# Two modulation chunks moved between the projection chunks, and the first norm's sums of squares placed between the four that stay

### What does this kernel compute?

```python
def rms_norm(x, g):
    x32 = x.astype(jnp.float32)
    y = x32 * lax.rsqrt(jnp.mean(x32 * x32, axis=-1, keepdims=True) + EPS)
    return (y * g.astype(jnp.float32)).astype(x.dtype)

def trunk_layer(x, c, lw, mix_fn):
    b, t, d = x.shape
    mod = (jax.nn.silu(c) @ lw['w_mod'] + lw['b_mod']).reshape(b, N_MOD, 1, d)   # w_mod is 1024 x 6144
    shift1, scale1, gate1 = mod[:, 0], mod[:, 1], mod[:, 2]
    shift2, scale2, gate2 = mod[:, 3], mod[:, 4], mod[:, 5]
    h = rms_norm(x, lw['norm1']) * (1 + scale1) + shift1
    q, k, v, logf, gates = project_in(h, lw['w_in'], lw['b_f'])   # h @ w_in; q, k, v are its first 3072 columns
    (o_sb, o_dil, o_fox), state = mix_fn(q, k, v, logf)           # three kinds of attention
    ...
    x = x + gate1 * (merged @ lw['w_o'])
    h2 = rms_norm(x, lw['norm2']) * (1 + scale2) + shift2
    x = x + gate2 * hier_moe(h2, ...)
```

### What was edited?

The first stage keeps four modulation chunks. The other eight and the six projection chunks go through the ring in the order of a list `MIXED`, unrolled, with two modulation chunks in a row in two places. The norm's sums of squares are put behind the first three modulation chunks on TensorE, its root ahead of the fourth chunk's copy on ScalarE, and the eight multiplies ahead of the fourth chunk's output on VectorE. A fold of a modulation chunk is now done behind the first tile of the next projection chunk. ScalarE's gain waits for its own semaphore step, since the multiplies are done before the gain is.

```diff
--- before.py
+++ after.py
@@ -117,7 +117,7 @@
     "routing": ("comb_ready", "rank_mm", "exp_id", "onehot_ready", "slots_mm", "slots_ready"),
     "rt_dve": ("rt_sub", "rt_d"),
     "rt_act": ("rt_exp", "rt_dexp"),
-    "c_steps": ("c_e", "c_silu", "c_t", "cT_ready"),
+    "c_steps": ("c_e", "c_silu", "c_t", "cT_ready", "gain_ready"),
     "f_steps": ("f_mm", "f_abs", "f_ln"),
     "xs_steps": ("xs_mm", "xs_part", "xs_fold"),
 }
@@ -434,6 +434,9 @@
 
 
         PV_STEPS = 6
+        MODS = 4
+        MIXED = [("z", 0), ("m", 4), ("z", 1), ("m", 5), ("m", 6), ("z", 2), ("m", 7),
+                 ("z", 3), ("m", 8), ("m", 9), ("z", 4), ("m", 10), ("z", 5), ("m", 11)]
         OVER_AT = [n // 2 if n % 2 == 0 else OVER - 1 - n // 2 for n in range(OVER)]
         FIRST = (0, 1)
         STICK = ((2, 3), (4, 5), (6, 7), (8,))
@@ -481,22 +484,20 @@
                              src.rearrange("(k p) n -> p k n", p=P)).then_inc(sem(f"ld_w{slot}"), 16)
 
             wm, wi, wo = I["w_mod"][0], I["w_in"][0], I["w_o"][0]
-            for c in range(6):
+            for c in range(MODS):
                 if c >= 3:
                     sp.wait_ge(sem("w_used"), c - 2)
                 chunk(c, c % 3, wm[:, 512 * c:512 * c + 512])
             sp.dma_start(wf_sb[:, :, :], wi[:, 3072:3078].rearrange("(k p) n -> p k n", p=P)).then_inc(sem("ld_f"), 16)
             sp.dma_start(bf_sb[:, :], I["b_f"].rearrange("l (n o) -> (l n) o", o=1)).then_inc(sem("ld_f"), 16)
 
-            for n in range(12):
-                if n < 3:
-                    sp.wait_ge(sem("w_used"), 4 + n)
-                elif n % 2:
-                    sp.wait_ge(sem("z_mm"), 4 * ((n - 3) // 2 + 1))
+            for t, (kind, c) in enumerate(MIXED):
+                if t < 3:
+                    sp.wait_ge(sem("w_used"), MODS - 2 + t)
                 else:
-                    sp.wait_ge(sem("w_used"), 6 + (n - 3) // 2 + 1)
-                c = n // 2
-                chunk(6 + n, n % 3, wm[:, 3072 + 512 * c:3584 + 512 * c] if n % 2 else wi[:, 512 * c:512 * c + 512])
+                    was, c0 = MIXED[t - 3]
+                    sp.wait_ge(sem("z_mm"), 4 * c0 + 4) if was == "z" else sp.wait_ge(sem("w_used"), c0 + 1)
+                chunk(MODS + t, (MODS + t) % 3, (wi if kind == "z" else wm)[:, 512 * c:512 * c + 512])
             k = 0
             for hh in range(2):
                 for g in range(3):
@@ -937,52 +938,52 @@
             pe.wait_ge(*done_at("cT_ready"))
             pe.wait_ge(sem("x_evA"), 4)
             pe.wait_ge(sem("x_evD"), 4)
-            for c in range(6):
+            for c in range(MODS):
                 if c >= 3:
                     pe.wait_ge(sem("mod_ev"), c - 2)
                 pe.wait_ge(sem(f"ld_w{c % 3}"), 16 * (c // 3 + 1))
                 mod_chunk(c % 3, c % 3)
                 if c:
                     pe.wait_ge(sem("mod_rows"), c)
-                    (mod_turn if c < 5 else mod_fold)((c - 1) % 3, (c - 1) % 3)
-            pe.wait_ge(sem("mod_rows"), 6)
-            mod_fold(2, 2)
-
-            def norm_sums(n):
-
-                for k in range(KD):
-                    pe.wait_ge(sem("sq"), KD * n + k + 1)
+                    mod_turn((c - 1) % 3, (c - 1) % 3)
+                for k in ((0, 1, 2), (3, 4, 5), (6, 7), ())[c]:
+                    pe.wait_ge(sem("sq"), k + 1)
                     last = mm_tokens(5, ones, hT[:, k, :], k == 0, k == KD - 1)
-                last.then_inc(sem("ss"), 1)
-
-            norm_sums(0)
-
+                    if k == KD - 1:
+                        last.then_inc(sem("ss"), 1)
+            pe.wait_ge(sem("mod_rows"), MODS)
+            mod_turn((MODS - 1) % 3, (MODS - 1) % 3)
 
             pe.wait_ge(sem("h_ready"), 2)
-            pe.wait_ge(sem("mod_ev"), 6)
-            def turn_modulation(i, u):
-                pe.wait_ge(sem("mod_rows"), i * 3 + (7 + u))
-                mod_fold(u, 4 + u)
-
-            with pe.Fori(0, 2) as i:
-                for v in range(6):
-                    slot, u = v % 3, v // 2
-                    pe.wait_ge(sem(f"ld_w{slot}"), i * 32 + (48 + 16 * (v // 3)))
-                    if v % 2:
-
-                        pe.wait_ge(sem("mod_ev"), i * 3 + (4 + u))
-                        mod_chunk(slot, 4 + u)
-                        continue
-                    for j in range(4):
-                        n = 4 * u + j
-                        pe.wait_ge(sem("z_ev"), i * 12 + max(0, n - 1))
-                        for k in range(KD):
-                            w = wring[:, slot, 512 * k + 128 * j:512 * k + 128 * j + 128]
-                            last = mm_tokens(2 * (n % 2), w, hT[:, k, :], k == 0, k == KD - 1)
-                        last.then_inc(sem("z_mm"), 1)
-                    if u:
-                        turn_modulation(i, u - 1)
-                turn_modulation(i, 2)
+            pe.wait_ge(sem("mod_ev"), MODS)
+
+            folds = []
+
+            def fold_late():
+                for c in folds:
+                    pe.wait_ge(sem("mod_rows"), c + 1)
+                    mod_fold(c % 3, 4 + c % 3)
+                folds.clear()
+
+            for t, (kind, c) in enumerate(MIXED):
+                slot = (MODS + t) % 3
+                pe.wait_ge(sem(f"ld_w{slot}"), 16 * ((MODS + t) // 3 + 1))
+                if kind == "m":
+                    pe.wait_ge(sem("mod_ev"), c - 2)
+                    mod_chunk(slot, 4 + c % 3)
+                    folds.append(c)
+                    continue
+                for j in range(4):
+                    n = 4 * c + j
+                    if n >= 2:
+                        pe.wait_ge(sem("z_ev"), n - 1)
+                    for k in range(KD):
+                        w = wring[:, slot, 512 * k + 128 * j:512 * k + 128 * j + 128]
+                        last = mm_tokens(2 * (n % 2), w, hT[:, k, :], k == 0, k == KD - 1)
+                    last.then_inc(sem("z_mm"), 1)
+                    if j == 0:
+                        fold_late()
+            fold_late()
 
 
             pe.wait_ge(sem("ld_f"), 32)
@@ -1523,6 +1524,7 @@
 
             def gain_and_shift(n, shift):
 
+                act.wait_ge(*done_at("gain_ready"))
                 for k in range(KD):
                     act.wait_ge(sem("x_normed"), KD * n + k + 1)
                     last = f(hT[:, k, 0:SEQ], hT[:, k, 0:SEQ], ACT.Identity, scale=gainA[:, k, 0:1],
@@ -1540,26 +1542,25 @@
             act.wait_ge(sem("x_evA"), 4)
             squares()
 
-            for c in range(6):
+            for c in range(MODS):
+                if c == MODS - 1:
+                    norm_root(0)
                 act.wait_ge(sem("w_used"), c + 1)
                 if c >= 3:
                     act.wait_ge(sem("mod_t"), c - 2)
                 A.copy(mod_rows[:, c % 3, :], banks[c % 3]).then_inc(sem("mod_rows"), 1)
-            norm_root(0)
             gain_and_shift(0, 0)
 
 
-            with act.Fori(0, 2) as i:
-                for n in range(12):
-                    act.wait_ge(sem("z_mm"), i * 12 + (n + 1))
-                    A.copy(zT[:, bass.ds(i * 12 + n, 1), :].rearrange("p o (a b) -> p (o a) b", a=2),
-                           halves(2 * (n % 2))).then_inc(sem("z_ev"), 1)
-                    if n % 4 == 3:
-
-                        u = n // 4
-                        act.wait_ge(sem("w_used"), i * 3 + (7 + u))
-                        act.wait_ge(sem("mod_t"), i * 3 + (4 + u))
-                        A.copy(mod_rows[:, u, :], banks[4 + u]).then_inc(sem("mod_rows"), 1)
+            for kind, c in MIXED:
+                if kind == "m":
+                    act.wait_ge(sem("w_used"), c + 1)
+                    act.wait_ge(sem("mod_t"), c - 2)
+                    A.copy(mod_rows[:, c % 3, :], banks[4 + c % 3]).then_inc(sem("mod_rows"), 1)
+                    continue
+                for n in range(4 * c, 4 * c + 4):
+                    act.wait_ge(sem("z_mm"), n + 1)
+                    A.copy(as_halves(zT[:, n, :]), halves(2 * (n % 2))).then_inc(sem("z_ev"), 1)
 
 
             act.wait_ge(*done_at("f_abs"))
@@ -1830,17 +1831,18 @@
             def gain(n, shift, norm):
 
                 bn = vecT[:, norm:norm + 8].unsqueeze(2).to_broadcast([P, KD, 9])
-                link(stt(gainA[:, :, :], modT[:, shift + 8:shift + 16, :], 1.0, bn, ALU.add, ALU.mult))
+                stt(gainA[:, :, :], modT[:, shift + 8:shift + 16, :], 1.0, bn, ALU.add, ALU.mult
+                    ).then_inc(sem("c_steps"), 1)
+                dve.wait_ge(*done_at("gain_ready"))
 
             def normed(n):
                 dve.wait_ge(sem("rs"), n + 1)
                 for k in range(KD):
                     tt(hT[:, k, :], xT[:, k, :], rstd[:, :], ALU.mult).then_inc(sem("x_normed"), 1)
+
+            def modulate(n, shift):
+
                 dve.wait_ge(sem("x_normed"), KD * (n + 1))
-
-            def modulate(n, shift):
-
-                normed(n)
```

(20 more changed lines are left out.)

### Where does the old version spend its time?

The page is one execution under the profiler, slowest core; times in us unless marked ns, Lnnn a source line. Parts: engine busy times, 40 slices in busy tenths (PEclk is TensorE's granted clock), DMA queues, the critical chain, the costliest instruction groups (busy, mean ns, idle before and its releaser), DMA issues.

```text
span 1468.5 us, 21249 instructions
## 1 busy us (share of the span) xinstructions
PE 1200.8 (82%) x7743; PEld 811.7 (55%) x7743; DVE 444.9 (30%) x1088; ACT 285.3 (19%) x613; POOL 228.3 (16%) x307
## 2 busy tenths in 40 slices
PE   4599999878899999968788888869994677677780
PEld 2277777556577777745555555547443444444440
DVE  4200000374322223234444434435356011111116
ACT  2200000142222222122222222213110111111112
POOL 1000000050011112200000000000000344444430
PEclk9799999998799999987899898879996688899895
DMA  8814332139534420099887989839312678788965
GB/s 305 300 38 171 138 115 104 31 117 311 200 123 167 145 88 31 31 302 304 293 267 244 292 288 310 274 138 368 110 47 101 220 288 313 301 312 327 389 254 194
DMA packets 112579, 306.55 MB, mean 209 GB/s; under 512 B 18710, under 2 KB 32815, under 8 KB 103216
## 3 DMA queue, kind: packets, MB, share of 16 engines
q1 hardware_dynamic: 95344, 251.93, 48.7%
q0 software_dynamic: 16576, 49.10, 9.1%
q10 hardware_dynamic: 576, 4.46, 0.9%
HBM read 304.35 MB, written 45.81 MB: 238 GB/s over the span
## 4 chain that ended last, share of the span: by engine, by line
PE 71%; DVE 9%; issue 8%; DMA 6%; SPq 3%; ACT 2%; POOL 0%; DVEq 0%; POOLq 0%; ACTq 0%
PE psum L891 59%; PE psum L1192 6%; DVE arena L1786 3%; DMA wring<-in_w_mod 2%; PE psum L1231 2%; DMA hT<-gate_tiles 2%; PE psum L1456 1%; SPq L531 1%; PE psum L1113 1%; DVE wring L1794 1%; DMA oT<-expert_in_rows,arena 1%; DVE arena L1794 1%; DVE xT L2169 1%; DVE arena L752 1%; SPq L589 1%
## 5 line engine op out<-in xcount | busy, mean ns | idle before, releaser
L891 PE MATMUL psum<-hT,wring 128*128 128x272 f32 x1216 | 291.9, 399 | 8.3 <-ACT hT L1508 8.3
L891 PEld LDWEIGHTS psum<-hT,wring 128*128 128x128 f32 x1216 | 231.4, 193 | 70.0 <-issue 22.2
L891 PE MATMUL psum<-wring,arena 128*8 128x128 f32 (+4 forms) x1136 | 150.6, 440 | 14.9 <-DMA wring<-in_w_mod 9.3
L891 PE MATMUL psum<-arena 128*8 128x128 f32 (+5 forms) x1424 | 153.0, 327 | 6.4 <-DVE arena L1786 3.5
L891 PE MATMUL psum<-wring,hT 128*64 128x256 f32 x512 | 74.1, 453 | 59.5 <-issue 59.5
L891 PEld LDWEIGHTS psum<-arena 128*8 128x8 f32 (+3 forms) x1424 | 83.4, 112 | 56.5 <-issue 40.5
L891 PEld LDWEIGHTS psum<-wring,arena 128*8 128x8 f32 (+3 forms) x1136 | 61.4, 115 | 82.2 <-issue 66.2
L891 PEld LDWEIGHTS psum<-wring,hT 128*64 128x64 f32 x512 | 44.6, 165 | 84.3 <-issue 72.4
L804 POOL TENSOR_SCALAR wring<-wring,arena 128x384 f32<-128x384 f32 (+6 forms) x32 | 45.7, 1428 | 253.6 <-DVE arena L2043 253.6
L1192 PE MATMUL psum<-small,arena 128*128 128x128 f32 x392 | 66.7, 327 | 14.4 <-DMA arena<-in_cache_kv 9.6
L1794 DVE SCALAR_TENSOR_TENSOR arena<-psum,arena 128x128 f32<-128x128 f32 x32 | 11.2, 351 | 222.2 <-ACT arena L1508 173.8
(11 more groups left out here) (243 smaller groups left out, 1368.5 us busy)
## 6 DMA issues: line engine op xcount, KB each, us to landing
arena<-in_cache_kv SPq DMA_DIRECT2D x128, 320.0 KB, 3.5
wring<-in_w_mod SPq DMA_DIRECT2D x12, 2048.0 KB, 12.4
arena<-in_w SPq DMA_DIRECT2D x24, 1024.0 KB
wring<-in_w SPq DMA_DIRECT2D x24, 1024.0 KB
xT<-in_cache_kv SPq DMA_DIRECT2D x64, 320.0 KB, 3.5
wring<-in_cache_kv SPq DMA_DIRECT2D x64, 320.0 KB, 3.5
out_dil_sample<-in_cache_dil SPq DMA_DIRECT2D x8, 2044.0 KB, 11.4
wring<-in_w_in SPq DMA_DIRECT2D x6, 2048.0 KB, 11.6
```

The costliest lines, as they stand in the source:

```text
L891: return T.matmul(out, lhsT, rhs, start=start, stop=stop, **k)
```

### How fast was the old version?

| | |
|---|---|
| time, median of 3 (us) | 1467.54 (1464.45 to 1474.27) |
| the profiled execution (us) | 1470.18, its span 1468.5 |
| mean granted TensorE clock | 0.893 |
| TensorE busy (us, share of the span) | 1200.8 (82%) |
| VectorE, ScalarE, GpSimd busy (us) | 444.9, 285.3, 228.3 |
| HBM, read and written (MB) | 304.35, 45.81 |
| chain that ended last: TensorE, VectorE, issue, DMA | 71%, 9%, 8%, 6% |

### Did it help?

The kernel now needs 0.51% more time.

The change made the kernel slower: 1475.53 us (median of 8, 1470.22 to 1480.18) against 1466.87 us, ratio 1.0051 with a 95% interval of 1.0029 to 1.0073. Forecast were 1461 us and a range of 1453 to 1468.

The account below looks back on a forecast made before the run. DMA bound up to 51 us, TensorE bound from the first projection matmul on; 19 us gained in front, less 5 moved work, 8 waits, 1 clock, plus 1 loop boundaries, about -6 us: 1461 us, range 1453 to 1468.

Parts of the forecast that it names:

- the two waits: Projection stage: third and fifth projection chunks load only after second and fourth; about 4 us idle twice, 8 us in all.
- the lower clock behind them: TensorE behind the two new waits in the projection stage: perhaps 1 to 2 us lost to a lower clock.
- the gain in front: First stage: sums between the chunks let the projection start near 53 us instead of 72.29, 19 us earlier.
- The root: Norm in the first stage: root ready near 40 us, after which VectorE multiplies eight times, to 46 us.
- the price of the moved work: Projection stage, TensorE full: two more modulation chunks at 2.6 us each, 5.2 us in all.
- the loop's boundaries: Projection stage: about 1 us won because the loop's boundaries are gone.
- the time of one load: Ring load of 2.1 MB: 5.4 us at 388 to 396 GB/s, with some 2 us before its data flow.
- the rest should shift along: Everything after the changed stage: moves with the earlier finish, with no cost term of its own.
- The way to slower that the forecast named: Projection stage: clock drops at both new waits, slowing a tile each, with loads nearer 11.6 us: 1469 us.
- The sum: Whole kernel: -19 + 5 + 8 + 1 - 1, about -6 us, so 1461 us.

### Why was the prediction wrong?

**The measured outcome and its cause.** The change costs 8.7 us (ratio 1.0051, 1.0029 to 1.0073). It starts the projection 17.5 us earlier, at 54.83 instead of 72.29 us, and gives back 19.3 us before the projection stage is over: 199.15 us from the first projection matmul to the forget gate's (the first one behind the projection) before, 218.42 us after. The largest part of that, 13.9 us, is two waits that the new order of the ring makes (5.72 and 5.09 us) and the slower tiles behind them (a tile is a quarter of a projection chunk; 8.99 and 9.29 us against 7.60, together 3.1 us). Shown by experiment: with only the order changed, so that no projection chunk has to load during a mere pair of modulation chunks, the kernel took 1459.94 us against the change's 1477.92 measured beside it, and was faster than before (ratio 0.9937, 0.9901 to 0.9973). The change is slower because of its order, not because two chunks were moved or the sums placed elsewhere.

**The failed steps.** The forecast put the two waits at 8 us and the lower clock behind them at 1 to 2; they measured 10.8 and 3.1 us in one trace, 10.5 and 5.8 in the other, and taking them away was worth 18 us. And it let everything behind the projection shift along at no cost, where the change lost another 4 to 7 us whose cause stays open.

**Right: the gain in front, nearly.** The forecast put the projection's start at 53 us, 19 earlier; measured were 54.83 and, in a second trace, 55.13. The root was ready when forecast, at 40.4 us. The multiplies started 2.7 us behind it, at 43.12, since VectorE does them behind the third chunk's output, and TensorE turns (transposes) the third chunk only after it has computed the fourth, whose data came at 40.11 us and not at 38.88 as forecast. The forecast had the work of each engine right and missed one place in VectorE's order. With the sums placed early and all else as before the projection started at 60.82 us and the kernel took 1460.6 us (ratio 0.9948, 0.9912 to 0.9984), so this half of the change pays by itself, though by less than the 13 us by which the projection stage ended earlier. With the two chunks moved in the change's order and the sums left behind the four chunks the kernel loses: 1479.83 us, ratio 1.0088 (1.0056 to 1.012).

**Right: the price of the moved work.** Two more modulation chunks in a full stage were put at 5.2 us. The stage grew by 19.3 us, of which waits and slow tiles are 13.9; 5.4 us are left. The 1 us that the forecast took off for the loop's boundaries does not show: with its loops unrolled the kernel before needed 198.0 us for the stage, against 198.1, 198.1 and 199.2 in three traces with them.

**Wrong in size: the two waits.** The forecast saw them and where they stand, at "about 4 us idle twice, 8 us in all". They are 10.8 us. What was mis-sized is the time of one load: 5.4 us of data and 2 us ahead of it, 7.4 us. The awaited load took 9.3 us (issued 119.50, used 128.76), the second one 8.6. Part of that could be read from the kernel before, where loads of this size with one other behind them took 7.8 to 8.4 us. The rest comes with the new order: the two modulation chunks that fill the wait also free their slots, and the next loads go out 1.9 and 3.6 us behind the awaited one. While it was on its way 0.84 MB of those others came in, 2.2 us at 388 GB/s; in the second wait the same reckoning gives 8.8 us at 301 GB/s, 2.65 MB, 0.55 MB too much, 1.4 us, and that wait is indeed the shorter one (5.09 us). Both are upper bounds of what the sharing cost. A load of 1.05 MB with none beside it took 5.2 us, 2.5 us more than its data at 388 GB/s; by that a chunk alone would take an estimated 7.9 us, and the sharing would be 1.3 and 0.7 us. The Trainium skill, page "DMA: Bandwidth & Descriptors", section "Anatomy of one DMA", gives about 2 us as the fixed cost of one DMA issued by GpSimd. The loads here are issued by the sync engine, and the trace has 2.5 us. That the sharing is the reason for the rest is worked out from bytes and times; no run held the later loads back, and in the order without waits two loads with only one other behind them took 9.1 and 9.2 us.

**Wrong in size: the clock.** The forecast allowed "perhaps 1 to 2 us of lower clock". The tiles behind the waits cost 3.1 us extra in the first trace (granted clock 0.84 and 0.81 over them), 5.8 us in the second (10.66 and 10.38 us, clock 0.70 over the first) and 5.2 us in the kernel with only the chunks moved, each after 4.8 to 5.7 us of idle time that followed 3.64 us of modulation work. The granted clock falls from 2.4 to 1.2 GHz (0.50 of full speed) by the end of the wait and comes back within the tile: behind the first wait it was at 1.00 again from 133 us on in the one trace, and from 135 us on in the other. The Trainium skill, "TensorE: Matmul & The Clock Gate", Part 1, names these two levels and says that the number of slow matmuls varies from run to run; the traces agree (8.99 and 10.66 us behind waits of 5.72 and 5.58 us). Tiles behind modulation work with no wait ahead of it took 7.60 us.

**Wrong: "the rest should shift along".** Up to the forget gate the change is 1.8 us behind before in one trace and some 4 us in the other; the measured loss is 8.7 us, and the 4 to 7 us between lie behind the projection. The expert stage took 273.6 and 273.9 us in the change, and 268.1, 266.6 and 270.2 us in three traces of the kernel before. From the forget gate to the end, the four traces with moved chunks have 1200.0 to 1203.8 us, the five without 1191.2 to 1201.9. But the traces do not show that the moved chunks do it: in the kernel before alone they differ by 10.5 us, and the one with only the sums placed early is of an execution 9 us faster than its kernel's median. Estimated from the medians, that kernel too loses 4.1 us behind the projection, as those with moved chunks do (3.1 to 6.9 us). Unrolling the projection loop is not enough to do it: before, so unrolled, took as long as before (ratio 0.9991, 0.9958 to 1.0023) with an expert stage of 269.4 us. What does it stays open. It does not change the verdict on the order: the kernel with the order that makes no wait has the late loss too (1203.8 us in its trace) and is still faster than before.

**The way to slower that the forecast named.** It was this very mechanism, a lower clock at both waits and longer loads, at 1469 us or 1.5 above before. Measured up to the forget gate were +1.8 and some +4 us, so it came about, and the forecast had it as a side case only. Its own prices in full (loads of 11.6 us, so 15.5 us of waits, and 3.4 us of clock at each) would have come to -19 + 5 + 15.5 + 6.8 - 1 = some +7 us, 1475 us. That this is the measured time would be luck: the loads took 9.3 and 8.6 us, and the rest was lost elsewhere.

**The sum.** Forecast: -19 + 5 + 8 + 1 - 1 = -6. Measured up to the forget gate: -17.5 + 5.4 + 10.8 + 3.1 = +1.8 us in one trace, -17.2 + 5.2 + 10.5 + 5.8, some +4, in the other; then 4 to 7 us that no term had.

### What carries over to other kernels?

In a ring of n slots the load of a chunk may start when the chunk n places earlier is done, so look at what lies between the two in the order of use: if that is shorter than one load, there is a wait, and it comes back at each such place. The kinds of chunk should alternate so that a long one always lies between; here that alone was worth 18 us. Cost the awaited load by what such loads took from issue to landing (7.8 to 8.4 us here), not by its bytes. Then add something for the loads that are released right behind it, and the slower matmuls behind a wait of some 5 us, 1.4 to 3.1 us each here.

### What did the runs show of the hardware?

- An awaited load is not served alone when others are issued behind it: of 2.94 MB moved during the first wait 0.84 MB belonged to later loads, and the 2.1 MB chunk took 9.3 us from issue to use, where 7.8 to 8.4 us were seen in the kernel before.
- The same wait costs differently in its clock: 5.72 us ahead of a tile of 8.99 us, and 5.58 us ahead of one of 10.66, in two executions of one kernel; the granted clock was 0.50 at the start of both tiles.
- A stage that is bound by loads differs between executions of the same kernel by 3.6 us in 268 (266.6 to 270.2), more than many changes are worth.
